# A two-layer hybrid trunk on one core: semaphore clears and a table load moved into stages, first expert rows, last gate store and border products rearranged

## The edit

- normalise: ScalarE makes the high part of a tile right after that tile is written, not one tile later; VectorE makes the low part of tile 0 before it writes tile 1.
- project: GpSimd's subtraction for the first two weight blocks is cut into four pieces; after it GpSimd clears the rested semaphores of the layer before.
- gate_matrices: the first four row gathers are issued at the end of this stage; the last gate matrix is stored in three parts, rows 32 to 80 first with a semaphore of their own; TensorE runs four 128x512 products more after the last gate product, whose results are not used.
- experts: the loads of v_rest wait for the middle part of that store alone; TensorE runs eight products of 128x384 at the start, whose results are not used; ScalarE takes a square root (loading that function's table) before the last squares; GpSimd resets and clears the ring's semaphores behind the last row, and g_load's behind the first finished tile.
- the clearing and the extra meeting of engines between layers go.

```diff
@@ -146,10 +146,8 @@
                     ins = act.activation(n["whole"](t)[:, k, :], ps[:, 4 + 2 * (t % 2), k * P:(k + 1) * P],
                                          ACT.Identity, bias=modT[:, sh, k, c:c + 1], scale=modT[:, sc, k, c:c + 1])
                 ins.then_inc(n["ta"], 1)
-                if t >= 1:
-                    high(t - 1)
+                high(t)
                 between(t)
-            high(NT - 1)
         if dve is not None:
             link = n["link"]
             dve.wait_ge(n["rt"], 1)
@@ -170,6 +168,8 @@
                 c = 0 if t == 0 else 1
                 if t + 1 < NT:
                     scaled(t + 1)
+                if t == 1:
+                    low(0)
                 dve.wait_ge(n["tp"], t + 1)
                 if t >= places:
                     dve.wait_ge(n["ls"], t - places + 1)
@@ -178,7 +178,7 @@
                                             modT[:, sc, 4 + k, c:c + 1], modT[:, sh, 4 + k, c:c + 1],
                                             ALU.mult, ALU.add)
                 ins.then_inc(n["td"], 1)
-                if t >= 1:
+                if t >= 2:
                     low(t - 1)
             low(NT - 1)
         if pe is not None:
@@ -230,12 +230,8 @@
         link(dve.tensor_tensor(scale, scale, col(mod_bias[:, at + 1, :], 2), ALU.add))
         link(dve.scalar_tensor_tensor(scale, scale, 1.0, col(norm, 2), ALU.add, ALU.mult))
 
-    def clear_counts(sems, gathered=()):
-
-        for s in gathered:
-            nc.gpsimd.wait_ge(s, 16 * (2 * GT * SLOTS // RING))
-        for s in gathered:
-            nc.gpsimd.dma_reset(range(s.num, s.num + 1))
+    def clear_counts(sems):
+
         for s in sems:
             nc.gpsimd.sem_clear(s)
         nc.all_engine_barrier()
@@ -529,8 +525,12 @@
             def _(pool):
                 for c in range(2):
                     pool.wait_ge(w_high, c + 1)
-                    pool.tensor_tensor(w_lo[:, c % 2, :, :], w_raw[c % 2], w_hi[:, c % 2, :, :],
-                                       ALU.subtract).then_inc(w_split, 1)
+                    for k in range(0, KD, 2):
+                        ins = pool.tensor_tensor(w_lo[:, c % 2, k:k + 2, :], w_raw[c % 2][:, k:k + 2, :], w_hi[:, c % 2, k:k + 2, :],
+                                                 ALU.subtract)
+                    ins.then_inc(w_split, 1)
+                for s in rested_sems:
+                    pool.sem_clear(s)
 
             @block.vector
             def _(dve):
@@ -1679,6 +1679,7 @@
     gm_taken = K.sem("gm_taken")
     gm_stored = [K.sem(f"gm_stored{i}") for i in range(2)]
     g_own = K.sem("g_own")
+    g_part = K.sem("g_part")
 
     def gather(pool, n):
 
@@ -1707,6 +1708,10 @@
                                          ).then_inc(g_in[q], 16)
                             sp.dma_start(gt[:, q, NB - 1, :, :], gmat[:, 0, blocks, :]).then_inc(g_own, 16)
                         sp.dma_start(v_first[:, :], a["v"][l, 0]).then_inc(v_in[0], 16)
+                        for (lo, hi), done in (((32, 80), g_part), ((0, 32), gm_stored[1]), ((80, NKEYS), gm_stored[1])):
+                            sp.dma_start(gates_dram[NB - 1, :, lo * GB:hi * GB],
+                                         gmat[:, 0, lo:hi, :].rearrange("p a b -> p (a b)")).then_inc(done, 16)
+                        return
                     sp.dma_start(gates_dram[i * 2 + b], gmat[:, 1 - b, :, :].rearrange("p a b -> p (a b)")).then_inc(gm_stored[b], 16)
 
                 with sp.Fori(0, turns - 1) as i:
@@ -1751,6 +1756,8 @@
                             n = q * 4 + r
                             ins = pool.tensor_scalar(hot2[:, q % HOTS, r, :], iota[:, :], stage[:, 1, n:n + 1], None, ALU.is_equal)
                         ins.then_inc(hots_pool, 1)
+                for n in range(PER):
+                    gather(pool, n)
 
             @block.tensor
             def _(pe):
@@ -1765,6 +1772,9 @@
                         for r in range(4):
                             ins = pe.matmul(ps[:, q % 8, r * P:(r + 1) * P], hot2[:, s, r, :], hot1[:, s, r, :], start=True, stop=True)
                         ins.then_inc(hots_used, 1)
+                pe.wait_ge(gm_taken, turns * 2 * quads + 1)
+                for _ in range(4):
+                    pe.matmul(ps[:, 0, :], hot2[:, 0, 0, :], hot1[:, 0, :, :].rearrange("p a b -> p (a b)"), start=True, stop=True)
 
             @block.scalar
             def _(act):
@@ -1821,6 +1831,7 @@
     late_sems = u_in + row_in + gm_stored + [g_load] + [
         s for s in mixer_sems if s not in K.cleared] + K.sems[K.sems.index(gm_stored[1]) + 1:]
     early_sems = [s for s in K.sems if s not in late_sems and s not in mixer_sems]
+    rested_sems = [s for s in late_sems if s not in row_in and s is not g_load]
     DOT_BODIES = BODIES // 2
     DOTS = GT * SLOTS
 
@@ -1856,9 +1867,10 @@
                         if b % 4 == 3 and not last:
                             load_g(g, 2 + b // 4)
 
-                sp.wait_ge(gm_stored[1], 16 * (NB // 2) + 16)
+                sp.wait_ge(g_part, 16)
                 for b in range(1, 4):
                     load_v(0, b)
+                sp.wait_ge(gm_stored[1], 16 * (NB // 2) + 32)
                 with sp.Fori(0, BODIES - 1) as i:
                     body(i)
                 body(BODIES - 1, last=True)
@@ -1903,6 +1915,8 @@
                             hidden(g, b + 2)
                         outputs(g, b, first=first and b == 0, last=last and b == BODY - 1)
 
+                for k in range(KD):
+                    pe.matmul(ps[:, 7, 0:TD], hd_hi[:, 0, 0:P], hd_hi[:, k, :], start=True, stop=True)
                 hidden(0, 0)
                 hidden(0, 1)
                 body(0, first=True)
@@ -1942,13 +1956,14 @@
                 with act.Fori(DOT_BODIES, BODIES - 1) as i:
                     body(i)
                 body(BODIES - 1, last=True)
+                act.activation(rstd[:, 14:15], one_col[:, :], ACT.Sqrt)
                 for t in range(NT):
                     act.wait_ge(x_done, t + 1)
                     squares(act, f_squares, t, t, picked_rows[:, 2 + t, :])
 
             @block.gpsimd
             def _(pool):
-                for n in range(RING):
+                for n in range(PER, RING):
                     gather(pool, n)
                 for j in range(NKEYS):
                     for n in range(RING + PER * j, min(RING + PER * (j + 1), 2 * DOTS)):
@@ -1956,6 +1971,14 @@
                         gather(pool, n)
                     for s in early_sems[2 * j:2 * j + 2]:
                         pool.sem_clear(s)
+                pool.wait_ge(row_used, 2 * DOTS)
+                for s in row_in:
+                    pool.wait_ge(s, 16 * (2 * DOTS // RING))
+                for s in row_in:
+                    pool.dma_reset(range(s.num, s.num + 1))
+                    pool.sem_clear(s)
+                pool.wait_ge(x_done, 1)
+                pool.sem_clear(g_load)
 
             @block.vector
             def _(dve):
@@ -2016,7 +2039,7 @@
                     dve.wait_ge(row_used, i * (BODY * PER) + BODY * PER)
                     dve.tensor_copy(dots[:, :, bass.ds(i * each, each)], dots_now[:, :, :]).then_inc(dots_done, 1)
                     dve.wait_ge(dots_done, i + 1)
-                dve.wait_ge(gm_stored[1], 16 * (NB // 2) + 16)
+                dve.wait_ge(gm_stored[1], 16 * (NB // 2) + 32)
                 link(dve.memset(y[:, :, :], 0.0))
                 dve.wait_ge(dots_act, 1)
                 link(dve.tensor_tensor(dots[:, :, :], dots[:, :, :], gates[:, :, :], ALU.mult))
@@ -2049,7 +2072,6 @@
 
     with nc.Fori(0, DEPTH) as l:
         layer(l)
-        clear_counts(late_sems, row_in)
 
 
     fg = sb("fg", [P, D])
```

## The computation

```python
h = rmsnorm(x, norm1_g) * (1 + sc1) + sh1
x = x + g1 * (concat(mlstm(h), spatial_gating(h), latent_attention(h)) @ w_out)
h2 = rmsnorm(x, norm2_g) * (1 + sc2) + sh2
# experts: 8 heads, top-16 of 128 x 128 product keys
act = gelu(einsum('thkd,td->thk', u_tab[eidx], h2))
x = x + g2 * einsum('thk,thkd->td', gates * act, v_tab[eidx])
```

## The kernel as it stood

| | |
|---|---|
| time, median of 3 runs | 3883.98 us (3870.03 to 3893.32) |
| profiled execution: its own time | 3859.55 us |
| profiled execution: span | 3857.6 us |
| TensorE busy | 3540.4 us (92%) |
| VectorE busy | 3416.4 us (89%) |
| ScalarE busy | 1417.8 us (37%) |
| GpSimd busy | 1981.1 us (51%) |
| DMA | 1033.73 MB, mean 268 GB/s |
| mean granted TensorE clock | 0.958 |

### One profiled run, no edit

The page is one execution under the profiler, slowest core; times in us unless marked ns, Lnnn a source line. Parts: engine busy times, 40 slices in busy tenths (PEclk is TensorE's granted clock), DMA queues, the critical chain, the costliest instruction groups (busy, mean ns, idle before and its releaser), DMA issues. The chain is left out here.

```text
span 3857.6 us, 60730 instructions
## 1 busy us (share of the span) xinstructions
PE 3540.4 (92%) x20320; PEld 3189.7 (83%) x20320; DVE 3416.4 (89%) x7139; ACT 1417.8 (37%) x2492; POOL 1981.1 (51%) x1556
## 2 busy tenths in 40 slices
PE   4989998679999999999978999958799999999997
PEld 4957798569999999999877678957799999999996
DVE  8976769979999999999989666799799999999998
ACT  3332332573333333333333223317533333333332
POOL 0000123587777678877600002228777777777774
PEclk9989999899999999999989889979999999999998
DMA  6720101259999999999956001103799999999996
GB/s 241 237 72 24 63 29 35 110 227 406 405 405 405 405 404 389 403 398 406 348 190 223 24 1 63 45 18 153 286 405 405 405 405 405 390 406 406 405 405 267
DMA packets 307563, 1033.73 MB, mean 268 GB/s; under 512 B 31289, under 2 KB 83321, under 8 KB 301249
## 3 DMA queue, kind: packets, MB, share of 16 engines
q0 software_dynamic: 147456, 536.94, 35.3%
q1 hardware_dynamic: 159938, 494.71, 34.0%
HBM read 977.45 MB, written 53.56 MB: 267 GB/s over the span
## 5 line engine op out<-in xcount | busy, mean ns | idle before, releaser
L1686 POOL DMA_INDIRECT picked_rows<-in_v_rows,chosen x512 | 828.1, 1617 | 240.1 <-issue 121.3
L1686 POOL DMA_INDIRECT picked_rows<-in_u_rows,chosen x512 | 745.8, 1457 | 326.5 <-DVE dots_now L1991 212.2
L1881 PE MATMUL ps<-hd_hi,u_hi 128*128 128x384 f32 x2048 | 700.7, 342 | 27.5 <-DVE u_lo L1966 14.4
L1881 PE MATMUL ps<-hd_hi,u_lo 128*128 128x384 f32 x2048 | 696.3, 340 | 0.0
L1881 PE MATMUL ps<-hd_lo,u_hi 128*128 128x384 f32 x2048 | 695.8, 340 | 0.0
L1999 DVE SCALAR_TENSOR_TENSOR y<-picked_rows,dots_now,y 128x1024 f32<-128x1024 f32 x512 | 647.2, 1285 | 10.8 <-DMA picked_rows<-in_v_rows,chosen 10.1
L1991 DVE CUSTOM_DVE_ANT_0 picked_rows<-picked_rows,h2rows 128x1024 f32<-128x1024 f32 x512 | 616.5, 1222 | 26.4 <-DMA picked_rows<-in_u_rows,chosen 25.4
L1892 PE MATMUL ps<-v_hi,a_lo 128*128 128x512 f32 x1536 | 474.6, 390 | 0.0
L1892 PE MATMUL ps<-v_hi,a_hi 128*128 128x512 f32 x1536 | 473.4, 389 | 0.6 <-DVE v_lo L1985 0.6
L1892 PE MATMUL ps<-v_lo,a_hi 128*128 128x512 f32 x1536 | 472.9, 389 | 0.0
L1881 PEld LDWEIGHTS ps<-hd_hi,u_hi 128*128 128x128 f32 x2048 | 389.0, 190 | 38.3 <-DVE u_lo L1966 28.5
(11 more groups left out here) (320 smaller groups left out, 7129.2 us busy)
## 6 DMA issues: line engine op xcount, KB each, us to landing
u_raw<-in_u SPq DMA_DIRECT2D x256, 512.0 KB
v_rest<-in_v SPq DMA_DIRECT2D x192, 512.0 KB
mod_ring<-in_ada SPq DMA_DIRECT2D x96, 512.0 KB, 4.4
gates_dram<-gmat SPq DMA_DIRECT2D x12, 4096.0 KB, 11.6
gt<-gates_dram SPq DMA_DIRECT2D x60, 768.0 KB
v_first<-in_v SPq DMA_DIRECT2D x64, 512.0 KB
wq<-in_wq SPq DMA_DIRECT2D x32, 512.0 KB, 3.5
w_odd<-in_w_in SPq DMA_DIRECT2D x8, 1024.0 KB, 6.5
```

What stands on the lines that cost most here:

```text
L1686: pool.indirect_dma_start(picked_rows[:, n % RING, :], None, a[table], bass.IndirectOffsetOnAxis(ap=chosen[:, m % GT, m // GT:m // GT + 1] ...
L1881: ins = pe.matmul(ps[:, b % 2, 0:TD], (u_hi, u_lo)[wl][:, b % 2, k, :], (hd_hi, hd_lo)[hl][:, k, :], start=(k == 0 and n == 0), stop=(k == ...
```

## On the chip

The edit saved 0.53% of the run time.

| kernel | median | range | runs | ratio to before, 95% interval |
|---|---|---|---|---|
| before | 3878.44 us | 3860.39 to 3893.32 | 6 | |
| the change | 3849.22 us | 3839.91 to 3862.15 | 6 | 0.9947 (0.9921 to 0.9972) |

The kernel is a little faster; how much is part of what follows. Each ratio is against executions of before made beside it, since the median of before itself moved: 3878.44 us here, 3868.90 us (35 executions) beside the first four experiments, 3866.01 us (17) beside the second measurement. The profiled execution of the change took 3853.9 us (span 3851.8 us), 5.8 us of span less than that of before.

What follows compares the result with a forecast made beforehand. Experts keep TensorE busy 100.00 of 100 us, unchanged, so three short stretches decide. Entry 7, layer's end 7 and normalisation 4 make 18 us a layer, 36 in two, taken as 33 for overlap: 3851 us, between 3828 and 3873.

Steps and rivals of the forecast that it cites:

- a gain of over 0.5%: Whole kernel: faster by over 0.5%, chance 0.76; within 0.5% had 0.20, slower 0.04.
- The entry of the experts: Experts' start: earlier gathers win nearly all of VectorE's 6.4 us, warm clock 2 us, stage's end 1 us later; net 7 us.
- the forecast's other side: Full transfers cannot follow an earlier start; early rows delay gates, additions lengthen the stage's end: 3905 us; slower given 0.04.
- The warm clock: Experts' entry: border products keep TensorE's clock up into the first hidden products, about 2 us.
- The layer's end: Before the root: clears leave the 7.73 us gap, 1.28 us table load moves ahead, 1.5 us barrier stays; net 7 us.
- The normalisation: Earlier splitting and GpSimd's subtraction in four pieces save 3 us here, 1 us in the second normalisation; net 4 us.
- the second normalisation: The layer's second normalisation: 1 us saved by the same edits, part of the normalisation's net 4 us.

Runs made afterwards that it cites:

- the first four experiments: First rows gathered in the experts again (0.9976), eight rows in gate stage (0.9980), both on the change; new layer's end alone on before (0.9991); change with old end (0.9987).
- the second measurement: The change, unaltered, measured again over 12 runs against the kernel before: 3859.27 us, ratio 0.9977 (0.9954 to 1.0000).

## Looking back

### Why the time came out as forecast and its terms did not

The forecast was 3851 us, and the change took 3849.22 us when first measured and 3859.27 us when measured again; faster, by a ratio of 0.9947 (0.9921 to 0.9972) and then 0.9977 (0.9954 to 1.0000). Both times lie in the range given; a gain of over 0.5%, called the likeliest, was seen by the first measurement alone. That it came within 2 us of the forecast is luck. The sum behind the forecast did not hold: it counted 36 us of savings and took 33, where the traces show 10.

**The main cause of the gain is the end of the layers.** There the clearing of semaphores by GpSimd and the meeting of all engines behind it went, which took 3.8 us ahead of the second layer (1937.8 to 1941.7 us in the trace of before); the loop's branch behind it took 0.9 us longer in the change (4.3 us against 3.4). The step from the last squares to the next layer's reciprocal fell from 9.36 to 6.50 us, and that to the final scaling from 8.07 to 4.59: 6.3 us in all. With that part alone put into the kernel before, the two steps fell by 7.3 us; with that part alone taken out of the change they rose again by 8.3. Over all traces the two steps sum to 10.1 to 13.5 us in the six with the new end and to 17.4 and 19.4 us in the two with the old. The profiled spans say the same once the mixers (from the end of the last projection product to the first write of gmat), which vary from one profile to the next, are taken off: 10.2 and 9.9 us less than before in the two profiles of the change, 7.5 us less with the new end alone, 1.4 us less with all of the change but the new end. In the timings these parts weigh too little to be shown by themselves (0.9991, 0.9976 to 1.0007, for the new end alone, and 0.9987, 0.9973 to 1.0001, for the rest alone), so this rests on the traces.

**The entry of the experts: forecast 7 us a layer, found next to nothing.** The step said that gathers issued 6 us earlier would win nearly all of VectorE's 6.4 us wait for the first row, at the cost of 1 us at the stage's end. The wait did go: the first reduction starts at 872.64, right behind the gating. But the cost was 8 us: u_hi came 12.20 us behind the last write of gmat, where it had come 4.23 us behind.
That lost start is not what held the time, though, and here the forecast's other side was nearer than its sum. It named as the strongest risk that the transfers, full at 405 GB/s, could not follow an earlier start. Measured from the last write of gmat, the last output product ended at 1083.5 and 1083.1 us before and at 1081.8 to 1082.7 us in every other kernel that gathered whole rows and at most four of them in the gate stage, whether the first output came at 26.9 or at 30.2 us. Against before the change gained 1.4 and 0.5 us here; but the kernel with the new end alone, whose entry is that of before, ended at 1082.5 and 1082.6 us, so most of even that is the difference between two profiles. With the gathers moved back into the experts TensorE began its outputs 2.2 us sooner than in the change and ended no sooner. Half the row bytes, with the same work on VectorE and TensorE, ended 7.1 and 7.5 us sooner. So over gate end and experts together the transfers are a limit. An earlier start was given back around the first outputs: VectorE waited for rows and TensorE for VectorE, and then the granted clock fell to half for 3.4 us (885.6 to 889.0 us, with the gathers back in the experts), about 1.7 us by estimate, half of that stretch. TensorE busy for 100.00 of 100 us was read as the only limit of the long stretch. With half the row bytes TensorE was just as busy there, 400.00 of 400 us, so inside it TensorE is the limit; but the DMA share of 1.03 beside it left no room to use an earlier start.

The Trainium skill (DMA: Bandwidth & Descriptors, section "Issuing engines are not separate DMA queues") says that transfers started by different engines end up on the same 16 DMA engines and interleave. The trace is in line with that: GpSimd's first row took from 848.61 to 853.01 to land, 4.4 us, its fourth, beside SyncE's gate matrices, from 852.63 to 862.40, 9.8 us. How much of this is due to the rows ahead of the fourth was not told apart.

**The warm clock: forecast 2 us, found 1.** From the start of the first hidden product to the gelu behind the 24th it took 6.7 us before (849.54 to 856.27) and 5.8 us in the change (865.90 to 871.66). With the same added products but no gather in the gate stage it took 4.5 us (865.13 to 869.67), so the forecast's 2 us were there to be had, at a granted clock of 1.00. In the change TensorE stood idle from 853.7 to 863.2, as it waited for the drain, and the clock was at 0.50 until 868.9. That alone does not decide it: with the old layer's end put back TensorE stood as long, but its clock rose at 867.3, as the hidden products began, and they took 4.5 us too. In the kernel with no gather in the gate stage the clock fell later instead, as told above. The added products were not taken away by themselves, so what they alone are worth stays open.

**The layer's end: forecast 7 us a layer, found 2.9 and 3.5.** The forecast left 1.5 us of the 7.73 us gap, an estimate for which it gave no row, and moved the table load of 1.28 us away. Both were mis-sized. The gap fell only to 4.87 us, since about half of it was not clearing: behind the last meeting the engines reach the loop's branch at 1943.3 and do their first work of the next layer at 1947.6, and before the change they did so from 1941.8 to 1945.2. And the table load stayed where it was: at 1947.61 the root of the second layer loads its table again, though the early root had loaded it at 1926.97. The Trainium skill (ScalarE activation tables: per-element evaluation and per-set limits, section "Table sets in the compiler and the runtime") says that the compiler places table loads block by block. The trace fits that at the loop's head, where the root keeps its load of 1.28 us; behind the loop, where the early root always comes first, the last root has none. But the load that is gone there won nothing that shows: before and after, VectorE's reciprocal waits for the load of final_g, which SyncE now issues 0.6 us behind the last squares instead of 4.4. So the gain of both ends is that of the clears and the meeting, and none of it that of the table load.

**The normalisation: forecast 4 us a layer, found 0.5.** From the reciprocal to the first projection product it took 15.29 us before and 14.83 after, in both layers. The VectorE operation of 3.34 us did shrink (the five n_lo now take 1.2 to 2.3 us), but other waits took its place: the first n_lo takes 2.29 us, and ScalarE now waits 2.67 us for VectorE's half of a tile where it had waited for n_lo. For the 1 us forecast in the second normalisation there was no edit: the function that the change reorders is used for the first normalisation of a layer alone.

**What is left.** Ends 6.3, normalisations 0.9, gate end to last output 1.8 and 1.3 at the first layer's last squares (from the last output to them 11.0 us before and 9.7 in the change) make 10.3 us, against 10.2 us in the profiles once the mixers are taken off. That is a ratio of 0.9974, inside the second interval and 0.0002 outside the first. The last two of these terms are not clearly the change's: the step of 11.0 us takes 9.7 in the second layer of before and in every other trace, the one with the old end too. The rest of the first measurement is not explained by any step of the change; the mixers, whose code the change leaves alone, differed by 7 us between two profiles of the changed kernel. That such differences make up the rest is likely, but was not shown.

### What to carry to other kernels

Before counting an earlier start as a gain, look at the DMA share of the long stretch behind it: where it is full, measure from the start of its transfers to the end of its work, and see whether that sum moves. A gather issued at the end of a stage is not free if its engine must drain before the stage can end. Before counting on an operation moved out of the way, ask what else the next step waits for: here a load decided the kernel's end, and the moved table load won nothing. A change of small steps should be sized by steps between landmarks in the traces, since differences from one execution to the next in untouched stages can be as large as the whole change.

### What the runs showed of the hardware

GpSimd's drain at the end of a block waited for its indirect transfers to land: it ended 0.21 and 0.22 us behind the landing of the last of four rows and 0.37 and 0.38 us behind the last of eight, 8.5 to 10.7 us after the issue of the last gather had ended by the profile (853.57 and 862.62 in the first layer of the change; 860.74 and 870.44 with eight rows; 2748.28 and 2756.74, 2760.11 and 2770.83 in the second layers). And with the row gathers in flight SyncE was slower to issue: an ordinary load took it 3.62 us (v_first, at 853.89) where it had taken 0.52 us before. Which transfer is slow varies (in the second layer of the change it was a load of gt, 3.90 us), so the sum says more: the eight transfers from the gate end on took 8.2 to 9.1 us with four row gathers in the gate stage (six layers of three traces), 11.6 and 12.5 us with eight, and 4.6 to 5.0 us with none.
